# A two-layer streaming encoder on 8 cores: sums of squares on VectorE, modulation columns on TensorE, weights laid out by the host, and a norm spread over the attention's first steps

## The chip, the cores and the metric

The kernel runs on all 8 cores of one Trainium2 chip. Each core computes one of the 8 sequences of the batch, and the cores do not talk to each other. The metric is the device time of one execution in microseconds: that of the slowest core. "Before" is the median of three runs.

## The reference, cut

The model has 1024 features, 2048 tokens a sequence and two layers. Each layer is a token mixer and a squared-ReLU MLP; both normalise their input and their output (RMS norm), and a vector c per sequence gives a shift, a scale and a gate for each.

```
def hybrid_layer(x, c, ...):
    mod = jax.nn.silu(c) @ w_ada + b_ada
    shift_m, scale_m, gate_m, shift_f, scale_f, gate_f = jnp.split(mod, 6, axis=-1)
    h = rmsnorm(x, g_mix_pre) * (1.0 + scale_m[:, None]) + shift_m[:, None]
    z = h @ w_in                          # q, k, v, forget logits, pool, conv, 3 gates
    ...                                   # forgetting attention, pooling, short convolution
    merged = gates[0] * (br_a @ wa) + gates[1] * (br_b @ wb) + gates[2] * (br_c @ wc)
    x = x + gate_m[:, None] * rmsnorm(merged @ w_out, g_mix_post)
    h2 = rmsnorm(x, g_ff_pre) * (1.0 + scale_f[:, None]) + shift_f[:, None]
    y2 = jnp.square(jax.nn.relu(h2 @ w_ff1)) @ w_ff2
    return x + gate_f[:, None] * rmsnorm(y2, g_ff_post)
```

## The kernel before

Activations stand feature-major: 128 partitions hold 128 of the 1024 features (eight chunks, k), the free axis holds tokens, cut into four tiles (t) of 512. Weights are bf16 in SBUF and f32 in HBM; a DMA issued by GpSimd casts on the way. A weight tile has 128 x 4096 elements, and a ring of three slots takes 31 of them per layer in a fixed order (`RING_ORDER`, `next_weights` with its `pieces`, L1472 to L1486): value, key and query weights, two for pooling and convolution, eight for the gates with their branch projection (four pieces each), two for the output projection, and twice (for each half of the tokens, hf) eight for the first MLP matmul and eight for the second. `pieces` cuts them out of the weights' own arrays, so a partition's row of 4096 comes in runs of 128 or 512 elements.

Every engine has its own program, written out by hand, and they meet at semaphores only. The order is a list of units: in `stretch` a unit number u goes from 0 to 221. Units 0 to 37 are the output projection, 38 to 117 and 118 to 181 the two halves of the MLP (64 units of 8 matmuls, then 16 units of 32), 198 to 221 the projections q, k, v of tiles 0 and 1 of the next layer. The same numbers, with l = -1, serve the opening. Side work hangs on these numbers through tables: `SQY_AT` and `SQX_AT` say at which unit ScalarE squares a chunk, `STAT_AT` when TensorE sums squares, `RSTD_AT` when ScalarE makes the reciprocal root, `RES_AT` and `MULT_AT` when VectorE adds the residual or multiplies by the root, `MODU_AT` when ScalarE applies scale and shift and writes H; the `_START` tables are those of the opening. The key "p1" is the norm ahead of the mixer, "f1" that ahead of the MLP, "mix" and "f4" those behind them.

A norm's sum over features is made on TensorE: ScalarE squares a chunk into bf16 (`square_x`, `square_y`, L808), and a matmul with a matrix of ones adds it into a PSUM bank (`x_stats` L521, `y_stats` L530), eight a tile. For the MLP's output `y_stats` puts one such matmul behind each unit of 32 (L726).

The opening: SyncE loads a broadcast of c, vectors, x's tile 0 in two halves, constants, then tiles 1, 2 and 3, one after each of the first three weight tiles has landed (L1619 to L1636). GpSimd waits for half of tile 0 (L1581), then issues four modulation tiles (the shift and scale of layer 0's first norm; the last one in quarters) and value, key and query weights (L1582 to L1585), all on one queue. VectorE makes the 2048 modulation columns by multiplying each weight row with silu(c) and accumulating (`modulation`, L1091, 16 instructions), then ScalarE and VectorE write H of tile 0 (L857, L1423), and TensorE starts with the value units (`v_unit`, L551 and, for 8 forget logits, L554).

The attention (`attention`) has 160 steps of logits (L636, on the diagonal L639 adds the mask), exponential on ScalarE (`probabilities`, L909) and values (`mix_values`, L651). Between them TensorE works through `filling`: tiles 2 and 3 of q, k, v, then pooling and convolution. Tile 3's norm ends here: VectorE's eight products stand in its queue at the end of the stretch (MULT_AT (221, 8), MULT_START (219, 4)), through the two buffers of `xr`, and ScalarE modulates two chunks in each of the steps 0 to 3. `evict_q` (L1172) and its twin on ScalarE (L890, L892) copy the queries out of PSUM; logits(0) waits for them.

## Time and profile before

| | |
|---|---|
| median of 3 runs | 2159.61 us (2156.28 to 2160.1) |
| the profiled execution | 2158.36 us |
| its span on the slowest core (6 of 0 to 7) | 2156.8 us |
| spans of the eight cores | 2150.1 to 2156.8 us |
| TensorE, VectorE, ScalarE, GpSimd busy | 95%, 53%, 49%, 13% of the span |

The span runs from a core's first instruction to its last; the device time has some launch around it. Busy shares are means over stages with different limits, so the argument below takes stages one by one.

### The profile page before, as it was taken

The page shows a single profiled execution, that of the slowest core. Times are in us where ns is not written, and L with a number is a line of the kernel's source. Part 1 is how long each engine was busy: PE and PEld are TensorE (multiplying, and loading weights), DVE is VectorE, ACT ScalarE, POOL GpSimd, SP SyncE. Part 2 cuts the span into 40 slices and gives each one's busy share as a digit, 9 for nine tenths or more (in the row PEclk, how much of TensorE's full clock was granted, in tenths as well). Part 3 has the DMA queues.
Part 4 walks back from the last instruction along what each step waited for, and adds up shares of the span by engine and source line. Part 5 has one row for each costly group of instructions (what it writes and reads, how often), then busy time and mean ns, then how long its engine had stood idle before and what let it go on. Part 6 is the DMA issues. An engine that isn't in the chain of part 4 may idle for free.

```text
span 2156.8 us, 30904 instructions; the slowest of 8 cores (2150.1 to 2156.8 us)
## 1 busy us (share of the span) xinstructions
PE 2038.9 (95%) x9833; PEld 948.5 (44%) x10032; DVE 1137.9 (53%) x1637; ACT 1051.2 (49%) x1791; POOL 273.8 (13%) x270
## 2 busy tenths in 40 slices
PE   0889999999999999999998999999999999999995
PEld 0344444444444444444444444444444444444442
DVE  4366866777577500651047776666757751045204
ACT  2578997222486511452137799822237752133211
POOL 5002122111000010001120112211100001100010
PEclk9999999999999999999999999999999999999998
DMA  9605124979457787697750422175743677759772
GB/s 156 153 1 50 11 21 50 110 95 118 108 118 125 98 76 74 117 184 75 74 98 40 40 21 21 19 101 67 97 119 98 118 118 75 71 109 195 79 78 78
DMA packets 274666, 186.40 MB, mean 86 GB/s; under 512 B 219856, under 2 KB 262992, under 8 KB 267984
## 3 DMA queue, kind: packets, MB, share of 16 engines
q0 software_dynamic: 265360, 123.91, 49.4%
q1 hardware_dynamic: 9152, 60.50, 8.4%
q8 instruction: 89, 1.46, 0.3%
q14 instruction: 65, 0.53, 0.1%
HBM read 283.12 MB, written 25.17 MB: 143 GB/s over the span
## 4 chain that ended last, share of the span: by engine, by line
PE 82%; DVE 5%; DMA 4%; ACT 4%; issue 4%; POOL 0%; DVEq 0%; another core or an unknown queue 0%; ACTq 0%; SPq 0%; POOLq 0%
PE ps L726 20%; PE ps L715 19%; PE ps L674 14%; PE ps L651 5%; PE ps L585 5%; PE ps L636 5%; PE ps L689 5%; PE ps L575 3%; DMA ring<-w_in 2%; PE ps L551 2%; PE ps L704 2%; DMA ring<-w_ff 1%; ACT H L857 1%; DVE xr L1236 1%; PE ps L530 1%
## 5 line engine op out<-in xcount | busy, mean ns | idle before, releaser
L726 PE MATMUL ps<-M,ring 128*128 128x512 bf16 x2007 | 449.3, 379 | 2.3
L715 PE MATMUL ps<-H,ring 128*128 128x512 bf16 x2008 | 445.3, 379 | 5.1 <-DMA ring<-w_ff 2.9
L909 ACT ACTIVATE X<-ps,bias_sb 128x512 bf16<-128x512 f32 (+3 forms) x640 | 366.4, 626 | 37.2 <-PE ps L636 15.6
L674 PE MATMUL ps<-H,ring 128*128 128x512 bf16 x1506 | 359.6, 379 | 2.0 <-ACT Y L995 0.4
L715 PEld LDWEIGHTS ps<-H,ring 128*128 128x128 bf16 x2048 | 200.2, 98 | 244.7 <-issue 4.0
L726 PEld LDWEIGHTS ps<-M,ring 128*128 128x128 bf16 x2048 | 200.4, 98 | 241.6
L995 ACT ACTIVATE Y<-ps 128x512 f32<-128x512 f32 x192 | 113.9, 597 | 294.7 <-PE ps L674 294.6
L1390 DVE TENSOR_TENSOR M<-bias_sb 128x512 bf16<-128x512 f32 x128 | 88.3, 690 | 316.9 <-ACT bias_sb L1021 316.4
L864 ACT ACTIVATE Y<-ps 128x512 f32<-128x512 f32 x100 | 59.2, 592 | 371.3 <-PE ps L726 371.3
L651 PE MATMUL ps<-X,M 128*128 128x512 bf16 (+3 forms) x634 | 220.1, 347 | 11.6 <-ACT X L909 5.5
L674 PEld LDWEIGHTS ps<-H,ring 128*128 128x128 bf16 x1536 | 150.0, 98 | 181.5 <-issue 1.3
L1486 POOL DMA_DIRECT2D ring<-w_ff x64 | 81.7, 1276 | 936.0 <-PE ps L715 428.2
L1354 DVE TENSOR_TENSOR Y<-ps,Y 128x512 f32<-128x512 f32 x192 | 131.5, 689 | 95.6 <-ACT Y L995 95.5
L585 PE MATMUL ps<-H,ring 128*128 128x512 bf16 x496 | 177.4, 379 | 0.5
L636 PE MATMUL ps<-M 128*128 128x512 bf16 (+3 forms) x409 | 139.9, 343 | 4.4 <-ACT M L892 4.1
L575 PE MATMUL ps<-H,ring 128*128 128x512 bf16 x498 | 134.8, 387 | 8.8 <-DMA ring<-w_in 6.5
L1248 DVE RECIPROCAL xr<-ps 64x512 f32<-64x512 f32 x32 | 107.3, 3353 | 43.7 <-PE ps L651 43.3
L1021 ACT ACTIVATE bias_sb<-ps 128x512 f32<-128x512 f32 x128 | 75.9, 593 | 109.0 <-PE ps L715 96.9
L1142 DVE TENSOR_TENSOR Y<-Y,ry 128x512 f32<-128x512 f32 x104 | 71.1, 683 | 107.9 <-ACT ry L840 107.9
L704 PE MATMUL ps<-M,ring 128*128 128x512 bf16 x500 | 116.4, 379 | 0.6
L551 PE MATMUL ps<-ring,H 128*128 128x512 bf16 x246 | 72.8, 389 | 38.5 <-DMA ring<-w_in 33.7
L1390 DVE TENSOR_TENSOR M<-sqy 128x512 bf16<-128x512 f32 x104 | 71.7, 689 | 70.0 <-ACT sqy L1021 69.9
(136 smaller groups left out, 2217.5 us busy)
## 6 DMA issues: line engine op xcount, KB each, us to landing
ring<-w_ff POOLq DMA_DIRECT2D x64, 1024.0 KB, 10.9
X<-w_ada POOLq DMA_DIRECT2D x20, 1024.0 KB, 10.2
ring<-w_in POOLq DMA_DIRECT2D x64, 256.0 KB, 8.7
xmix<-M SPq DMA_DIRECT2D x4, 2048.0 KB, 10.9
xff<-X SPq DMA_DIRECT2D x4, 2048.0 KB, 6.9
X<-xmix SPq DMA_DIRECT2D x4, 2048.0 KB, 14.4
ring<-w_in POOLq DMA_DIRECT2D x6, 1024.0 KB, 22.5
X<-xT SPq DMA_DIRECT2D x4, 1024.0 KB, 12.6
```

The lines of the kernel that those rows point to most:

```text
L551: mv = e.matmul(out[:], lhsT=lhs, rhs=k8(s)[:, k, :], start=k == 0, stop=k == KD - 1)
L575: mm = e.matmul(out[:], lhsT=k8(s)[:, k, c * 128:(c + 1) * 128], rhs=H[:, t, k, :], start=k == 0, stop=k == KD - 1)
L585: mm = e.matmul(out[:], lhsT=k8(s)[:, k, n * 128:(n + 1) * 128], rhs=H[:, t, k, :], start=k == 0, stop=k == KD - 1)
L636: mm = e.matmul(out[:, off:TT], lhsT=kT[:, j // 4, h // 2, j % 4 * 128:(j % 4 + 1) * 128], rhs=q[:, h // 2, off:TT], start=True, stop=not ...
L651: mm = e.matmul(ps[b][:, off:TT], lhsT=V_sb[:, j, h // 2, h % 2 * 64:h % 2 * 64 + 128], rhs=PT[:, n % 8, off:TT], start=j == 0, stop=j == ...
L674: mm = e.matmul(out[:], lhsT=k8(s)[:, k, b * 128:(b + 1) * 128], rhs=H[:, t, k, :], start=k == 0, stop=k == KD - 1)
L704: mm = e.matmul(out[:], lhsT=k8(s)[:, k, c % 4 * 128:(c % 4 + 1) * 128], rhs=merged[:, t, k, :], start=k == 0, stop=k == KD - 1)
L715: mm = e.matmul(out[:], lhsT=k8(s)[:, k, cc * 128:(cc + 1) * 128], rhs=H[:, hf * 2 + tl, k, :], start=k == 0, stop=k == KD - 1)
L726: mm = e.matmul(out[:], lhsT=k32(s)[:, kc, :], rhs=aT(kc, tl), start=kc == 0, stop=kc == 31)
L909: e.activation(out=PT[:, n % 8, off:TT], in_=ps[n % 3][:, off:TT], func=AF.Exp, bias=bias_sb[:, g, h, j:j + 1], scale=0.125).then_inc(bank ...
L1354: e.tensor_tensor(out=out, in0=ps[banks.at(key)][:], in1=gsl[:, i % 4, :], op=ALU.mult).then_inc(banks.release(key), 1)
L1390: e.tensor_tensor(out=aT(kc, tl), in0=relu_of(hf, i), in1=relu_of(hf, i), op=ALU.mult).then_inc(a_ready.sem, a_ready.mark((l, hf, i)))
```

## The change

1. Weights laid out by the host. `pieces` goes; every weight tile is one DMA of contiguous rows from a new input `w_tiles`, the 8 forget columns come from `w_f`, the four opening modulation tiles from `w_ada0`, transposed for use as a matmul's weights.
2. The opening. TensorE makes the four modulation tiles' columns with 128 matmuls of one moving column (`start_columns`), after tile 0's statistics and ahead of the first value unit; VectorE adds the bias. c comes as 128 x 8 (`cT`), first on SyncE's queue. GpSimd waits for that c in place of x. x's tiles 1, 2 and 3 are issued by GpSimd, on the weights' queue: tile 1 between key and query weights, 2 and 3 after all columns are made.
3. Squares of the MLP's output. ScalarE squares chunk 0 into an f32 accumulator (`xr`), chunks 1 to 6 into two f32 buffers that the squared ReLU uses at other times; VectorE adds chunks 1 to 6 (`sum_squares`), the last sum into bf16; chunk 7 is squared into bf16. TensorE adds the sum and chunk 7: two matmuls with ones a tile.
4. Tile 3's first norm. VectorE's products move into the attention's steps 0 to 7, one a step, through four f32 buffers in `sqx`; ScalarE modulates one chunk a step. Its root is due a unit earlier in layer 1's stretch, its statistics a unit earlier in the opening. The first copy of attention sums no longer waits for it.
5. Table entries: tile 2's squares, root and residual behind the mixer two units earlier, tile 1's modulation ahead of the MLP two later.

The diff, cut:

```
-RES_AT = {... ("mix", 2): (41, .75), ...}
+RES_AT = {... ("mix", 2): (39, 0.75), ...}
-SQY_AT = {... ("mix", 2): (30, 1), ...}          RSTD_AT = {... ("mix", 2): 40, ("p1", 3): 220}
+SQY_AT = {... ("mix", 2): (28, 1), ...}          RSTD_AT = {... ("mix", 2): 38, ("p1", 3): 219}
-MULT_AT = {... ("p1", 3): (221, 8)}              MODU_AT = {... ("f1", 1): (32, 2), ...}
+MULT_AT = {...}                                  MODU_AT = {... ("f1", 1): (34, 2), ...}
-SQX_START = {("p1", 1): (198, 2), ("p1", 2): (206, 2), ("p1", 3): (213, 2)}
+SQX_START = {("p1", 1): (198, 2), ("p1", 2): (207, 2), ("p1", 3): (211, 2)}
-STAT_START = {... ("p1", 3): 218}                MULT_START = {... ("p1", 3): (219, 4)}
+STAT_START = {... ("p1", 3): 217}                MULT_START = {...}
...
+            return ("f4", hf * 2 + tl, {KD - 2: 0, KD - 1: KD - 1}[k]) if k >= KD - 2 else None
...
+        sqf = (relus[0], relus[1])
+        sum_bf, last_sq = sqx[:, 0:2, :], sqx[:, 2:4, :]
+        late_products = sqx[:].rearrange("p k t -> p (k t)").bitcast(F32).rearrange("p (n t) -> p n t", n=4)
...
+            def start_columns(n):
+                out, full = open_bank(("m", n), 1 + n)
+                if n == 0:
+                    e.wait_ge(sc_ready.sem, sc_ready[0])
+                if n < 3:
+                    e.wait_ge(mod_in[n].sem, mod_in[n][n])
+                for jj in range(4):
+                    if n == 3:
+                        e.wait_ge(last_start_in[jj].sem, last_start_in[jj][0])
+                    for k in range(KD):
+                        mm = e.matmul(out[:, jj:jj + 1], lhsT=mod_slot(n)[:, jj, k * 128:(k + 1) * 128],
+                                      rhs=scT[:, k:k + 1], start=k == 0, stop=k == KD - 1)
+                mm.then_inc(full, 1)
...
+                if what == "f4" and k == 0:
+                    e.wait_ge(sum_ready.sem, sum_ready[l, t, KD - 2])
+                    e.matmul(ps[b][:], lhsT=ones_bf[:], rhs=sum_bf[:, t % 2, :], start=True, stop=False)
+                    return
+                if what == "f4":
+                    e.wait_ge(sqf_ready.sem, sqf_ready[l, t, k])
+                    e.matmul(ps[b][:], lhsT=ones_bf[:], rhs=last_sq[:, t % 2, :], start=False, stop=True).then_inc(
+                        banks.full[b], 1)
+                    return
...
             x_stats(0, "p1", 0)
+            for n in range(4):
+                start_columns(n)
             stretch(-1, range(U_QKV[0], U_END))
...
+            def square_to_sum(l, t, k):
+                if k == 0:
+                    ...
+                    dst = xr[:, t % 2, :]
+                elif k == KD - 1:
+                    ...
+                    dst = last_sq[:, t % 2, :]
+                else:
+                    dst = sqf[square_slot(l, t, k)]
+                    if len(summed) >= 2:
+                        e.wait_ge(sum_ready.sem, sum_ready[summed[-2]])
+                    summed.append((l, t, k))
+                e.wait_ge(*banks.released(("y2", l, t // 2, k, t % 2)))
+                e.activation(out=dst, in_=y_of("f4", t, k), func=AF.Square).then_inc(
+                    sqf_ready.sem, sqf_ready.mark((l, t, k)))
...
-                    if n < 4:
-                        for k in (2 * n, 2 * n + 1):
-                            modulate(l, "p1", 3, k)
+                    if n < KD:
+                        modulate(l, "p1", 3, n)
...
+            def start_modulation(n):
+                ...
+                e.tensor_tensor(out=mod_sb[:, 0, 4 * g:4 * g + 4], in0=ps[banks.at(key)][:, 0:4],
+                                in1=vec_sb[:, 0, V_BADA + 4 * g:V_BADA + 4 * g + 4], op=ALU.add).then_inc(
+                    banks.release(key), 1)
...
+                if (what, t) == ("p1", 3):
+                    if k >= 4:
+                        e.wait_ge(h_ready.sem, h_ready[nl, what, t, k - 4])
+                    e.tensor_tensor(out=late_products[:, k % 4, :], in0=src[:, k, :], in1=rx[:, 1, :],
+                                    op=ALU.mult).then_inc(xr_ready.sem, xr_ready.mark((nl, what, t, k)))
+                    return
...
                 for n in range(len(STEPS) + 4):
+                    if n < KD:
+                        multiply(l, "p1", 3, n)
...
+            def sum_squares(l, t, k):
+                if k == 0 or k == KD - 1:
+                    return
+                acc = xr[:, t % 2, :]
+                e.wait_ge(sqf_ready.sem, sqf_ready[l, t, k])
+                ...
+                slot = square_slot(l, t, k)
+                e.tensor_tensor(out=sum_bf[:, t % 2, :] if k == KD - 2 else acc, in0=acc, in1=sqf[slot], op=ALU.add).then_inc(
+                    sum_ready.sem, sum_ready.mark((l, t, k)))
...
-                for dst, src in pieces(key, s):
-                    e.dma_start(out=dst, in_=src).then_inc(ring_in[s].sem, ring_in[s].mark(n, 16))
+                e.dma_start(out=ring[:, s, :], in_=w_tiles_d[key[1], tile_no(key)]).then_inc(
+                    ring_in[s].sem, ring_in[s].mark(n, 16))
...
-            e.wait_ge(x_start[0][0].sem, x_start[0][0][0])
+            e.wait_ge(c_in.sem, c_in[0])
             for n in range(4):
                 mod_weights(n)
-            for _ in range(3):
-                next_weights()
+            next_weights()
+            next_weights()
+            first_x(e, 1)
+            next_weights()
             e.memset(wpool_bf[:], 0.0).then_inc(wzero_ready.sem, wzero_ready.mark(0))
             value_ones(0)
             query_zeros(0)
+            e.wait_ge(*banks.filled(("m", 3)))
+            first_x(e, 2)
+            first_x(e, 3)
...
-            e.dma_start(out=c_row[0], in_=c_d.broadcast_to([128, D])).then_inc(c_in.sem, c_in.mark(0, 16))
+            e.dma_start(out=cT_sb[:], in_=cT_d[:, :]).then_inc(c_in.sem, c_in.mark(0, 16))
+            first_x(e, 0)
...
```

## Rows read from the trace of the kernel before

**Rows 1.** The cores: span and mean granted TensorE clock.
```profile
core 5: 2153.0 us, clock 0.993
core 6: 2156.8 us, clock 0.993
```
**Rows 2.** Stretches: us, busy us (instructions) per engine, clock, DMA share, GB/s.
```profile
0.00:53.50 53.50, 4.29 (x8) 0.84 (x8) 26.09 (x50) 12.24 (x17) 27.23 (x29) 1.00 0.96 156
...
757.00:865.00 108.00, 107.47 (x492) 48.92 (x500) 2.06 (x3) 18.37 (x30) 11.82 (x8) 1.00 0.77 74
```
**Rows 3.** Order of time, opening, core 6: start, us, instructions, idle before and its releaser.
```profile
14.14 1.78 POOL L1501 DMA_DIRECT2D Y<-w_ada  x3 [13.44 <-DMA X<-xT]
...
48.38 2.93 ACT L857 ACTIVATE H<-X,mod_sb,der 128x512 bf16<-128x512 f32 x4 [25.70 <-DVE mod_sb L1100]
...
53.55 0.59 PE L551 MATMUL ps<-ring,H 128*128 128x512 bf16 x1 [33.71 <-DMA ring<-w_in]
...
67.17 5.30 PE L575 MATMUL ps<-H,ring 128*128 128x512 bf16 x16 [4.16 <-DMA ring<-w_in]
...
89.94 0.38 PE L551 MATMUL ps<-ring,H 128*128 128x512 bf16 x1 [0.79 <-ACT H L857]
...
116.50 0.38 PE L636 MATMUL ps<-M 128*128 128x512 bf16 x1
```
**Rows 4.** Stretches of the loading, columns as in rows 2.
```profile
0.00:3.00 3.00, 0.00 (x0) 0.00 (x0) 0.32 (x3) 0.00 (x0) 0.20 (x4) 1.00 0.11 15
18.40:45.50 27.10, 1.44 (x3) 0.21 (x2) 21.23 (x37) 3.31 (x5) 22.77 (x18) 1.00 1.08 155
67.10:69.00 1.90, 1.83 (x5) 0.74 (x6) 0.00 (x0) 1.42 (x3) 0.00 (x0) 0.54 1.10 146
80.00:89.00 9.00, 8.61 (x32) 3.49 (x32) 6.43 (x17) 7.17 (x12) 3.50 (x1) 0.81 0.66 234
```
**Rows 5.** Order of time at the attention's heads, TensorE and ScalarE, core 6.
```profile
122.56 0.58 PE L651 MATMUL ps<-X,M 128*128 128x512 bf16 x1 [4.53 <-DVE M L1172]
...
132.24 0.38 PE L651 MATMUL ps<-X,M 128*128 128x512 bf16 x1
...
1151.39 1.52 ACT L857 ACTIVATE H<-xr,mod_sb,der 128x512 bf16<-128x512 f32 x2 [2.17 <-DVE xr L1128]
...
1155.90 0.43 PE L636 MATMUL ps<-M 128*128 128x512 bf16 x1 [4.09 <-ACT M L892]
```
**Rows 6.** Order of time, TensorE, layer 0's attention head, right after its idle time.
```profile
122.94 0.31 PE L636 MATMUL ps<-M 128*128 128x128 bf16 x1
123.04 0.31 PE L639 MATMUL ps<-mneg_bf,ident_bf 128*128 128x128 bf16 x1
```
**Rows 7.** Groups by line and form: busy us, mean ns | idle before, releaser.
```profile
L1361 DVE TENSOR_TENSOR Y<-Y 128x512 f32<-128x512 f32 x64 | 44.3, 692 | 11.4 <-DVE Y L1354 11.4
...
L554 PE MATMUL ps<-wf_bf,H 128*128 128x8 bf16 x256 | 43.5, 170 | 0.9 <-issue 0.2
...
L554 PEld LDWEIGHTS ps<-wf_bf,H 128*128 128x128 bf16 x256 | 24.8, 97 | 2.6
```
**Rows 8.** Order of time, TensorE, layer 0's attention head, core 5.
```profile
119.69 0.58 PE L651 MATMUL ps<-X,M 128*128 128x512 bf16 x1 [4.54 <-DVE M L1172]
```
**Rows 9.** Order of time, TensorE, second MLP matmul, the ones matmuls.
```profile
2105.46 0.38 PE L530 MATMUL ps<-sqy,ones_bf 128*128 128x512 bf16 x1
...
2112.58 0.38 PE L530 MATMUL ps<-sqy,ones_bf 128*128 128x512 bf16 x1
```
**Rows 10.** Groups by line, ScalarE, 116.5 to 133 us: busy us, mean ns | idle.
```profile
L857 ACT ACTIVATE H<-xr,mod_sb,der 128x512 bf16<-128x512 f32 x8 | 6.1, 805 | 0.7 <-DVE xr L1128 0.7
L909 ACT ACTIVATE X<-ps,bias_sb 128x512 bf16<-128x512 f32 (+3 forms) x11 | 5.6, 531 | 1.0 <-PE ps L639 0.9
L928 ACT ACTIVATE xr<-ps 64x512 f32<-64x512 f32 x2 | 1.2, 591 | 0.3 <-PE ps L651 0.2
```
**Rows 11.** Order of time, TensorE, first MLP matmul, layer 0, second half.
```profile
962.83 7.50 PE L715 MATMUL ps<-H,ring 128*128 128x512 bf16 x34 [2.90 <-DMA ring<-w_ff]
```

More of the change, by code:

```diff
@@ L267, with tile_no @@
 RING_ORDER = ring_order()
+TILES = 31
+def tile_no(key):
+    return {"v": 0, "k": 1, "q": 2, "p2": 3, "p4": 5, "p5": 13, "f2": 15, "f3": 23}[key[0]] + (
+        key[-1] if len(key) > 2 else 0)
 RING_NO = {key: n for n, key in enumerate(RING_ORDER)}
@@ L481, in out_place, with square_slot, first_x @@
                 e.wait_ge(x_ready.sem, x_ready[l, "mix", 1, KD - 1])
+        def square_slot(l, t, k):
+            added = [at for at in ff2_order(l, t // 2) if 0 < at[0] < KD - 1]
+            return added.index((k, t % 2)) % 2
+        def first_x(e, t):
+            for half in range(2):
+                k0 = half * 4
+                e.dma_start(out=x_of(0, "p1", t)[:, k0:k0 + 4, :], in_=xT_d[t, :, k0:k0 + 4, :]).then_inc(
+                    x_start[t][half].sem, x_start[t][half].mark(0, 16))
         def tables(l):
@@ L786, in square_x @@
                         e.wait_ge(*banks.filled(last_x_stats[0]))
+                    if (what, t) == ("f1", 0):
+                        e.wait_ge(h_ready.sem, h_ready[nl, "p1", 3, KD - 1])
                     last_x_stats[0] = ("st", nl, what, t)
+                    if what == "p1" and nl > 0 and t % 2 == 0:
+                        e.wait_ge(*banks.filled(("st", nl - 1, "f4", t + 1)))
                 if what == "f1":
@@ L797, in square_y @@
             def square_y(l, what, t, k):
+                if what == "f4":
+                    square_to_sum(l, t, k)
+                    return
                 n = sqy_ready.n
@@ L1112, in modulation @@
                         mod_ready.sem, mod_ready.mark((l, q)))
+            def start_modulation(n):
+                _, g = MODS[n]
+                key = ("m", n)
+                e.wait_ge(*banks.filled(key))
+                if n == 0:
+                    e.wait_ge(vec_in[0].sem, vec_in[0][0])
+                e.tensor_tensor(out=mod_sb[:, 0, 4 * g:4 * g + 4], in0=ps[banks.at(key)][:, 0:4],
+                                in1=vec_sb[:, 0, V_BADA + 4 * g:V_BADA + 4 * g + 4], op=ALU.add).then_inc(
+                    banks.release(key), 1)
+                if n == 1:
+                    e.wait_ge(*banks.released(("m", 0)))
+                    e.wait_ge(*banks.released(key))
+                    e.scalar_tensor_tensor(out=der[:, 0, 0:8], in0=mod_sb[:, 0, 8:16], scalar=1.0,
+                                           in1=vec_sb[:, 0, V_GMPRE:V_GMPRE + 8], op0=ALU.add, op1=ALU.mult).then_inc(
+                        mod_ready.sem, mod_ready.mark((0, 1)))
             products = [None, None]
@@ L1417, in vector_program @@
             for n in range(4):
-                for jj in range(4):
-                    modulation(n, jj)
-            e.wait_ge(mod_ready.sem, mod_ready[0, 0])
+                start_modulation(n)
+            e.wait_ge(mod_ready.sem, mod_ready[0, 1])
+            e.wait_ge(*banks.released(("m", 3)))
             for k in range(1, KD, 2):
@@ L1713, in _fm, with _tile, _tiles @@
     return np.ascontiguousarray(np.asarray(v, np.float32).reshape(-1, 128).T)
+def _tile(w):
+    return w.reshape(-1, 128, w.shape[1]).transpose(1, 0, 2).reshape(128, -1)
+def _tiles(w_in, w_branch, w_out, w_ff1, w_ff2):
+    cols = [w_in[:, c:c + 512] for c in (C_V, C_K, C_Q)]
+    cols += [np.concatenate([w_in[:, p + c * 128:p + (c + 1) * 128] for p in P2_COLS], axis=1) for c in range(2)]
+    cols += [np.concatenate([w_in[:, C_G + b * D + c * 128:C_G + b * D + (c + 1) * 128] for b in range(3)]
+                            + [w_branch[:, c * 128:(c + 1) * 128]], axis=1) for c in range(KD)]
+    cols += [w_out[:, h * 512:(h + 1) * 512] for h in range(2)]
+    cols += [w_ff1[:, g * 512:(g + 1) * 512] for g in range(8)]
+    cols += [w_ff2[:, c * 128:(c + 1) * 128] for c in range(KD)]
+    return np.stack([_tile(w) for w in cols])
 _NC_CACHE = {}
```

129 lines of the change are left out of this document (53 added, 76 removed), and 2 rows, old and new, of the table RSTD_AT.

## The prediction

> **What bounds the kernel now.** I read the cores first: the time is that of the slowest core, and core 6 stands 3.8 us above core 5, the next [rows 1]. The profiled execution took 2158.4 us, 1.6 more than core 6's span; the median of the runs is 1.2 above it, so a sum made on this execution may come out a microsecond low. Then the stretches [rows 2]: where the second MLP matmul runs, TensorE is busy over 99% of the time and VectorE 2%. There a matmul removed is time removed, and VectorE is free. In the first 53.5 us TensorE works 4.3 us while the DMA engines are 0.96 busy. Third, the order of time in the opening [rows 3]: GpSimd issues the modulation columns' weights only when half of x's first tile is there (13.4 us idle); tile 0's H is written from 48.4 us on; TensorE's first value matmul ends a 33.7 us wait for its weights, and a wait of 4.2 us for the key weights follows (a second such one, for the query weights, after it). Behind that wait the granted clock falls to the lower of its two levels, 1.2 GHz [rows 4]: 16 key matmuls take 5.30 us, against 3.45 (16 at 0.216) at 2.4 GHz. The opening is bound by its DMAs. Last the heads of the attention [rows 5]: TensorE idles 4.5 us in layer 0 and 4.1 in layer 1.
>
> **The opening.** How long does each load take? The four modulation tiles come at 155 GB/s landed [rows 4], so 1 MB of bf16, cast from 2 MB, takes 6.8 us. In the new layout every weight tile has the modulation tiles' shape, so 6.8. An x tile, 2 MB uncast, kept the engines 0.66 busy for 9 us at the end of the loading [rows 4]: 5.9 us; I take 6.3. Removed are the 512 KB broadcast of c ahead of x, and GpSimd's wait for x: it now waits for a 4 KB c. Data flows from about 3 us (before it the engines are 0.11 busy), so the value weights are there at 3 + 6.3 (x0) + 0.8 (vectors, constants, the f columns: an allowance) + 27.1 (four tiles) + 6.8 = 44.0 us, against 53.5. On the same GpSimd queue follow key weights 50.8, x1 57.1, query weights 63.9, x2 70.2, x3 76.5.
>
> TensorE must keep up with 128 one-column matmuls, each with its own weight load, which stand ahead of its first value matmul. No row has one. The nearest are the 128-column matmuls at the attention's head, which load weights too: 0.10 us from one to the next at the lower level [rows 6]. From above, a weight load (97 ns) and an 8-column matmul (170 ns) that hide nothing make 0.27 [rows 7]. The DMA's pace is 6.8/32 = 0.21 each. I take 0.10, as both have loads queued back to back: 3.4 us a tile, inside the load. The Trainium skill, "TensorE: Matmul & The Clock Gate", section "LDWEIGHTS (loading the stationary operand)", prices a weight load at its columns over 1.2 GHz, 107 ns; by it the sum is the same, by the unhidden rows the first rival holds. The trace's 97 ns agree with the price, but it hides them behind longer matmuls.
>
> After the last quarter tile (37.2 us) come 8 matmuls (0.8), a small add (0.2) and the modulation, 2.9 us on ScalarE [rows 3]: H at 41.1, before the value weights.
>
> From 44.0: the value units take 9.5 us as now (53.5 to 63.0, where the wait of 4.2 begins [rows 3]); two key units of eight matmuls 3.5: 57.0. Now tile 1's statistics want x1's squares: landing 57.1, four squares and an eviction on ScalarE 2.9 (at 0.59, the copies' mean [rows 10]), so 60.0, a new wait of 3 us, with 1.9 lost at the lower level behind it, as after the key weights now. Then two key units 3.5, statistics and sums 1.0, query 6.9, its weights long there: 73.3. Tile 1 took from 89.9 to 116.5 [rows 3], 26.6 us; its H is in time, as its statistics end at 60.3 and the root and eight products and modulations (0.8 each) are done by 70. So attention starts at 99.9, say 100.5, against 116.5: **-16.0 us** on core 6. Core 5 starts it 2.9 us earlier today (its idle ends at 119.7 where core 6's ends at 122.6 [rows 5, 8]), so -13.1.
>
> **The squares.** In the MLP's output each unit of 32 matmuls is followed by one with the ones matrix: 7.12 us a unit, 33 matmuls of 0.216 [rows 9]. Of eight such matmuls a tile, two stay; 48 go in eight tiles: 48 x 0.216 = **-10.4 us**. Added are 48 VectorE adds at 0.69 us [rows 7], 33 us where it is idle [rows 2]; the squares stay on ScalarE. The new wait, TensorE's for the sum through chunk 6, has eviction, square and add (1.9 us) behind it, hidden by a unit of 6.9. If that cover went, 8 x 1.9 us would come back at most. Near the end of layer 1 the add of step 196 stands ahead of tile 2's residual, but runs while ScalarE makes the root that the residual needs: 0.
>
> **The heads of the attention.** Today eight products of tile 3's norm stand in VectorE's queue ahead of a query eviction, held back by two buffers and by ScalarE, and TensorE waits for that eviction. Moved one to a step, with four buffers, they no longer do. But ScalarE's work stays: eight steps of an exponential (0.53) and a modulation (0.76), two copies (1.2) and the ninth exponential, 12.2 us [rows 10], where TensorE today takes 9.7 for the eight steps it then catches up on. From the first logits to the ninth step's values is 15.7 us now in layer 0 (116.5 to 132.2 [rows 3, 5]), then about 12.5: -3.2. In layer 1 ScalarE waits 2.2 us for VectorE, modulates, makes tile 3's root and only then evicts the query that TensorE waits for [rows 5]. The root (some 1.4 of the 3.0 us between those modulations and the logits; the rest are two copies), one step earlier, fits in that wait: -1.4; the pacing stays. Together **-4.6 us**, between 0 (ScalarE paces as now) and 11 (both waits vanish, 8.6, with some 2.4 at the lower level behind them).
>
> **Edits taken at nothing.** Tile 2's earlier squares and residual and tile 1's later modulation move work by two units of eight matmuls, 3.5 us, on ScalarE and VectorE: -1 to +2 a layer. Fewer DMAs per weight tile: GpSimd's queue is not what TensorE waits for. Faster MLP weights: on core 6 one tile came late and cost 2.9 us [rows 11]; without runs of 512 bytes that goes, **-2.9**, on that core alone.
>
> **Sum.** Core 6: 2156.8 - 16.0 - 10.4 - 4.6 - 2.9 = 2122.9. Core 5: 2153.0 - 13.1 - 10.4 - 4.6 = 2124.9. The slowest of eight lies above; I allow half of today's 3.8, and 1.6 outside the span: 2128.4, say **2128 us**.
>
> **The rivals.**
> - *TensorE's columns set the opening* (0.12). At 0.27 each they end at 17 + 34.6, H follows at 55; tile 0 then takes 25.3 without waits and tile 1 26.6: attention at 107, 2135 us. For it: small matmuls alone are slow in the rows. Against: weight loads are fetched ahead there.
> - *x by GpSimd's queue is slow* (0.12). If bytes landed, not bytes read, set its 155 GB/s, an x tile takes 13.6 us: x3 lands at 98, its statistics and the last query units put attention near 110: 2138 us. Against: with x on SP's queue the same engines land 234 GB/s [rows 4].
> - *Both heads' waits go wholly* (0.10): 11 instead of 4.6, 2122 us.
> - *The saved matmuls come back as waits* (0.06): the sums are late at each tile and ScalarE's squares hold up evictions: 2138 us. The change then does not do what it says.
> - *Slower* (0.03): the columns at over 0.45 us each, ahead of the first value matmul. From there the opening loses what squares and heads give; at 0.6 they end at 94, H comes at 97, attention starts at 149: 2177 us. No row adds up to more than 0.27, so it needs a stall that none shows.
>
> **Numbers.** The forecast keeps 0.57. The range 2115 to 2141 takes in the heads' full gain, an opening 9 us worse and all rivals but the slower. A measurement here cannot tell less than 0.2% (4 us) from no change; only the last case ends there or beyond: faster 0.96, same 0.01, slower 0.03.
>
> **What would show it.** Right: value weights near 44 us with H before them; a wait of some 3 us at tile 1's statistics; the attention's first logits at 98 to 103; 6.91 us a unit in the MLP's output and no wait at its ones matmuls; no idle above 1 us at the head of layer 0, ScalarE busy throughout. Wrong: H after the value weights, x tiles above 7 us in GpSimd's queue, or TensorE waiting for VectorE's sums.

## The result, and the profile after

The changed kernel takes **2127.5 us** (median of 2126.09, 2127.52 and 2130.52) against 2158.4 for the kernel before, timed beside it: ratio **0.986**, 95% interval 0.984 to 0.9879. (Executions in which one die's cores ran at a lower clock are left out here and in every comparison below.) The profiled execution is the one of 2130.52 us. Its cores, by core:

```profile
core 0: 2118.9 us, clock 0.996
...
core 5: 2121.3 us, clock 0.995
core 6: 2129.0 us, clock 0.993
```

Core 5 gained 31.7 us on [rows 1], core 6 27.8. Medians over the eight cores, worked out from the starts of TensorE's lines in the two traces, show where (us):

| | before | after |
|---|---|---|
| first value matmul | 51.8 | 46.1 |
| first logits of layer 0 | 113.3 | 99.7 |
| from there to the ninth step's values | 17.1 | 13.3 |
| each of four stretches of the second MLP matmul (core 5) | 113.3 | 110.7 |
| end of that stretch to layer 1's first logits (core 5) | 52.2 | 50.4 |
| span | 2152.2 | 2121.7 |

**The opening.** The order of time on core 6, which answers to [rows 3] (start, us, instructions, idle before and its releaser; GpSimd, then TensorE, then ScalarE):

```profile
3.74 1.74 POOL L1604 DMA_DIRECT2D Y<-w_ada  x3 [3.04 <-DMA cT_sb<-cT]
```
```profile
20.71 1.03 PE L568 MATMUL ps<-scT,Y 128*128 128x1 bf16 x32
26.07 0.99 PE L568 MATMUL ps<-scT,Y 128*128 128x1 bf16 x32 [4.33 <-DMA Y<-w_ada]
...
39.67 0.35 PE L568 MATMUL ps<-scT,Y 128*128 128x1 bf16 x8 [0.90 <-DMA Y<-w_ada]
45.72 0.59 PE L609 MATMUL ps<-ring,H 128*128 128x512 bf16 x1 [5.70 <-DMA ring<-w_tiles]
```
```profile
40.44 2.93 ACT L947 ACTIVATE H<-X,mod_sb,der 128x512 bf16<-128x512 f32 x4 [16.69 <-DVE mod_sb L1208]
```

GpSimd issues 10.4 us earlier. A tile's 32 column matmuls take 1.0 us, with 4.3 and 5.4 us of waiting for the next tile between them; H ends at 43.4, and the value weights come last.

**The squares** (TensorE, layer 1, core 6, answering to [rows 9]): units of 32 matmuls follow each other, with one ones matmul for the sum (L579) and one for chunk 7 (L583), and no wait at them:

```profile
2085.34 7.07 PE L784 MATMUL ps<-M,ring 128*128 128x512 bf16 x32
2092.24 0.38 PE L583 MATMUL ps<-sqx,ones_bf 128*128 128x512 bf16 x1
2092.46 13.98 PE L784 MATMUL ps<-M,ring 128*128 128x512 bf16 x64
2106.27 0.38 PE L579 MATMUL ps<-sqx,ones_bf 128*128 128x512 bf16 x1
```

**The head of layer 0** (TensorE, core 6, answering to [rows 5]): in place of one idle of 4.53 us for VectorE's eviction stand 0.80 and 0.78 (and a third, 1.00 us), each released by an exponential on ScalarE:

```profile
101.46 0.38 PE L709 MATMUL ps<-X,M 128*128 128x512 bf16 x1 [0.80 <-ACT X L999]
...
106.71 0.38 PE L709 MATMUL ps<-X,M 128*128 128x512 bf16 x1 [0.78 <-ACT X L999]
```

**What is new: core 6.** It stands 6.3 us above the next core, and one stretch makes it so. TensorE, then ScalarE, at the start of layer 0's gates (L1074 is the silu of the broadcast c for the next modulation, L1086 a gate's sigmoid):

```profile
352.21 2.29 PE L732 MATMUL ps<-H,ring 128*128 128x512 bf16 x5 [5.65 <-ACT Y L1086]
```
```profile
347.80 1.28 ACT L1074 ACT_TABLE_LOAD   x1 [10.80 <-DMA X<-c]
349.10 1.06 ACT L1074 ACTIVATE X<-X 128x1024 bf16<-128x1024 f32 x1
350.17 1.28 ACT L1086 ACT_TABLE_LOAD   x1
```

The silu stands in ScalarE's queue ahead of every sigmoid. On core 6 the broadcast landed 11.4 us after its issue, on the others 4.3 to 7.4. TensorE filled its banks and stopped for 5.65 us. Behind that stop the granted clock was 0.50 from 352 to 358 us: the first five matmuls took 2.29 us, 0.43 from one to the next, where eight take 1.89 at a granted 1.00. From the gates' start to the first MLP matmul core 6 needed 295.5 us, the others 286.8 to 288.6. In the other two executions of the median core 6 took 2120.6 and 2121.2 us in all.

### The profile page after: what moved, and what is told of

The parts are those of the page before. It is cut to its first block, busy times and chain, and to the rows that moved or that the text cites. A ratio compares the mean times of both kernels' runs of the same rounds, so it can differ in the third digit from the quotient of the medians.

```text
span 2129.0 us, 31268 instructions; the slowest of 8 cores (2118.9 to 2129.0 us)
## 1 busy us (share of the span) xinstructions
PE 2041.8 (96%) x10112; PEld 947.7 (45%) x10112; DVE 1152.1 (54%) x1655; ACT 1048.5 (49%) x1791; POOL 164.5 (8%) x216
## 4 chain that ended last, share of the span: by engine, by line
PE 88%; DVE 4%; DMA 3%; issue 2%; ACT 2%; POOL 0%; DVEq 0%; ACTq 0%; SPq 0%; POOLq 0%
PE ps L773 21%; PE ps L784 20%; PE ps L732 14%; PE ps L709 5%; PE ps L643 5%; PE ps L694 5%; PE ps L747 5%; PE ps L762 4%; PE ps L633 3%; PE ps L609 2%; DMA ring<-w_tiles 2%; DVE xr L1346 1%; PE ps L554 1%; DMA X<-c 1%; DVE X L1255 1%
## 5 line engine op out<-in xcount | busy, mean ns | idle before, releaser
L773 PE MATMUL ps<-H,ring 128*128 128x512 bf16 x2048 | 446.6, 379 | 0.0
L732 PE MATMUL ps<-H,ring 128*128 128x512 bf16 x1536 | 365.4, 381 | 5.9 <-ACT Y L1086 5.9
L1086 ACT ACTIVATE Y<-ps 128x512 f32<-128x512 f32 x192 | 113.9, 597 | 297.6 <-PE ps L732 297.5
L643 PE MATMUL ps<-H,ring 128*128 128x512 bf16 x512 | 183.5, 379 | 0.0
L1588 POOL DMA_DIRECT2D ring<-w_tiles x94 | 50.0, 533 | 1367.2 <-PE ps L773 440.4
L633 PE MATMUL ps<-H,ring 128*128 128x512 bf16 x512 | 133.8, 379 | 1.9 <-DVE X L1282 1.0
L1516 DVE TENSOR_TENSOR xr<-xr,bias_sb 128x512 f32<-128x512 f32 x21 | 14.5, 693 | 196.0 <-ACT bias_sb L898 196.0
L1112 ACT ACTIVATE sqy<-ps 128x512 f32<-128x512 f32 x104 | 61.7, 594 | 87.1 <-PE ps L773 85.3
## 6 DMA issues: line engine op xcount, KB each, us to landing
xmix<-M SPq DMA_DIRECT2D x4, 2048.0 KB, 10.4
```

What stands on the lines that cost most here:

```text
L633: mm = e.matmul(out[:], lhsT=k8(s)[:, k, c * 128:(c + 1) * 128], rhs=H[:, t, k, :], start=k == 0, stop=k == KD - 1)
L643: mm = e.matmul(out[:], lhsT=k8(s)[:, k, n * 128:(n + 1) * 128], rhs=H[:, t, k, :], start=k == 0, stop=k == KD - 1)
L732: mm = e.matmul(out[:], lhsT=k8(s)[:, k, b * 128:(b + 1) * 128], rhs=H[:, t, k, :], start=k == 0, stop=k == KD - 1)
L773: mm = e.matmul(out[:], lhsT=k8(s)[:, k, cc * 128:(cc + 1) * 128], rhs=H[:, hf * 2 + tl, k, :], start=k == 0, stop=k == KD - 1)
L1112: e.activation(out=relu_of(hf, i), in_=ps[banks.at(key)][:], func=AF.Relu).then_inc(banks.release(key), 1)
```

## The experiments

Each is the changed kernel with one edit; the ninth, tenth and twelfth have two. They ran in three groups, each beside the kernel before; in the last group that kernel's median core took 2154.2 us where it took 2152.2 and 2152.6 in the first two, so the last three experiments are compared with the ninth, which ran with them. Unless said otherwise, a time is the median over the eight cores of the profiled execution, one for each experiment. Experiments 1 and 8, which leave the opening alone, start the attention at 99.7 and 99.5 us, the changed kernel at 99.7; single cores differ by up to 2 us between these three.

**1. The squares summed by TensorE again.**
```
-            return ("f4", hf * 2 + tl, {KD - 2: 0, KD - 1: KD - 1}[k]) if k >= KD - 2 else None
+            return "f4", hf * 2 + tl, k
```
(and in the three programs the branches for the sum taken out)

> The changed kernel, with the squares of the MLP's output summed by eight matmuls with ones a tile again (nothing added on VectorE). Theory: in that stretch TensorE sets the pace, so the 48 matmuls cost their own time and nothing else: each of the four stretches of the second MLP matmul goes from 110.7 us to 110.7 + 12 x 0.216 = 113.3, the median core's span from 2121.7 to 2132.1 (+10.4), no other stage moves by more than 1 us. Rival: the adds, or ScalarE's squares behind them, delay something later (evictions, tile 2's residual): then taking them away gives part of it back, the four stretches still grow by 2.6 each but the span by 5 to 8 only.

Each of the four stretches took 113.3 us (+2.6), the span 2132.9 (+11.2), 10.4 of it there. TensorE on core 5, one ones matmul behind every unit, 7.12 us apart as in [rows 9]:

```profile
2093.08 0.38 PE L577 MATMUL ps<-sqy,ones_bf 128*128 128x512 bf16 x1
2093.29 7.07 PE L773 MATMUL ps<-M,ring 128*128 128x512 bf16 x32
2100.20 0.38 PE L577 MATMUL ps<-sqy,ones_bf 128*128 128x512 bf16 x1
```

The theory holds: nothing of the saved matmuls came back as a wait.

**2. Tile 3's products ahead of the attention again.**
```
+MULT_AT = {... ("p1", 3): (221, 8)}     MULT_START = {... ("p1", 3): (219, 4)}
-                    if n < KD:
-                        multiply(l, "p1", 3, n)
...
-                    if n < KD:
-                        modulate(l, "p1", 3, n)
+                    if n < 4:
+                        for k in (2 * n, 2 * n + 1):
+                            modulate(l, "p1", 3, k)
```

(the products go through `xr`, root and statistics stand at their old units)

> The changed kernel, with tile 3's first norm as before: eight products ahead of the attention in VectorE's queue through two buffers, two modulations a step, the root and the statistics at their old units. Theory: the late products are what shortened the attention's heads. TensorE's idle of about 4.5 us comes back behind layer 0's first logits and one of about 4.1 ahead of layer 1's; the first logits to the ninth step's values take 15.7 to 17 us in layer 0 again, against 13.3; the span grows by 3.4 + 1.2 = 4.6 us (3.5 to 5.5). Rival: ScalarE paced the head before as it does now, and the 3.4 us gained there came from elsewhere (the opening's other order, the clock): then the span grows by 1.5 us or less.

The span grew by 5.4 us: first logits to the ninth step's values took 16.9 us (+3.6), the end of the MLP to layer 1's first logits 1.5 more. Both waits are back, with the releasers of [rows 5] (TensorE, core 5):

```profile
107.12 0.58 PE L709 MATMUL ps<-X,M 128*128 128x512 bf16 x1 [4.54 <-DVE M L1274]
```
```profile
1133.49 0.59 PE L694 MATMUL ps<-M 128*128 128x512 bf16 x1 [3.78 <-ACT M L982]
```

The theory holds.

**3. The columns on VectorE.**
```
-            for n in range(4):
-                start_columns(n)
...
-                start_modulation(n)
+                for jj in range(4):
+                    modulation(n, jj)
...
+            e.dma_start(out=c_row0, in_=c_d.broadcast_to([128, D])).then_inc(c_in.sem, c_in.mark(0, 16))
```

> The changed kernel, with the opening's 16 modulation columns groups made by VectorE again from rows times a broadcast of silu(c) (512 KB more to load, ahead of x; GpSimd still starts on the small c, and the order of all other loads is kept). Theory A, loads set the opening and the columns are hidden either way: the last quarter tile lands at 39.5 + 1.7 (the broadcast's bytes at about 300 GB/s), H is written from 2.9 us behind it to 47, and the value weights land at 45.4 + 1.7 = 47.1, so attention starts 1 to 2.5 us later than 99.7 on core 5. Theory B, TensorE's columns made the shorter opening possible: VectorE's columns fall behind the tiles, H comes 3 us or more behind the value weights, and attention starts 4 to 8 us later.

I had bet on A; it is B. Attention started at 108.3 (+8.6), the span was 2130.4 (+8.7), although the loads hardly moved (on core 5 the value weights landed 0.4 us later). Where it waited (TensorE, core 5), and VectorE's groups of 20 to 54 us (busy, mean ns, idle before):

```profile
53.82 0.59 PE L612 MATMUL ps<-ring,H 128*128 128x512 bf16 x1 [30.45 <-ACT H L948]
```
```profile
L1185 DVE SCALAR_TENSOR_TENSOR Y<-Y,H 128x1024 bf16<-128x1024 bf16 x16 | 18.5, 1221 | 0.0
L1233 DVE TENSOR_TENSOR X<-X,rx 128x512 f32<-128x512 f32 x8 | 4.9, 686 | 24.8 <-ACT rx L931 24.8
```

Eight products of tile 0's norm stand ahead of the columns in VectorE's queue and wait until 26.3 us for x's second half and its root. Then 4.9 and 18.5 us follow without a gap, so H comes at 50.5 to 53.5, seven microseconds behind the weights. I had counted the loads and left VectorE's queue out.

**4. The weights cut out of their own arrays again** (`pieces` and its five inputs back, the four modulation tiles as they are).

> The changed kernel, with the weight tiles and the forget columns cut from the weights' own arrays again (runs of 128 or 512 elements; the four modulation tiles stay as the host lays them). Theory: short runs are slow to load. The value weights land 7.9 us behind the last quarter tile, not 5.9, and the key and query weights take 1 to 2 us more each, so attention starts 3 to 5 us later and the median core's span is 3 to 5 us longer; the MLP loses nothing on most cores and up to 3 us on single cores where a tile comes late. Rival: only the bytes count (2 MB read either way): attention starts within 0.7 us of 99.7 on core 5, and the span grows by less than 1.

Between the two: the first value matmul came 1.4 us later, attention 1.3, the span was 1.9 longer. The short runs are slow to load: behind what stands ahead of them in the queue, value, key and query weights took 7.3, 7.5 and 7.6 us, against 6.1, 6.3 and 6.1 in the changed kernel, but only 1.3 us of that reached the attention. TensorE's wait for the value weights, behind the last quarter tile's columns (core 5):

```profile
39.72 0.35 PE L571 MATMUL ps<-scT,Y 128*128 128x1 bf16 x8 [0.97 <-DMA Y<-w_ada]
47.96 0.58 PE L612 MATMUL ps<-ring,H 128*128 128x512 bf16 x1 [7.88 <-DMA ring<-w_in]
```

In the MLP four of eight cores waited 0.8 to 1.8 us in all for late tiles, three of them where core 6 did in [rows 11]; with the host's layout no core does, in twelve profiles.

**5. GpSimd waits for half of x's first tile again.**
```
-            e.wait_ge(c_in.sem, c_in[0])
+            e.wait_ge(x_start[0][0].sem, x_start[0][0][0])
```

> The changed kernel, with GpSimd waiting for half of x's first tile again (not for the small c) before it issues the modulation tiles. Theory: the opening is bound by bytes, so a later issue of the weights is partly made good by x landing sooner: half of x alone lands near 6 us instead of 8, GpSimd starts some 2.5 us later, all of x is there by 11 us instead of 15 to 18, and the value weights land 1 to 2 us later than 45.9 on core 5; attention starts 0.5 to 2 us later. Rival: the queue's start sets the end, and the whole delay comes back: value weights and attention 3 us later or more.

Nothing on the median: attention at 99.65, span 2120.9 (-0.7), though GpSimd started at 9.0 us on core 5 instead of 4.0. x's second half landed at 11.9 there instead of 15.1. On core 5 itself the value weights and the attention came 1.6 us later, but without this edit, in experiment 1, that core's attention is as late (101.2), so I read no cost from it. The queue's start does not set the end; that the bytes do fits this, and is not shown beyond it.

**6. x's tiles 1 to 3 by SyncE again.**
```
-            first_x(e, 1)
...
-            first_x(e, 2)
-            first_x(e, 3)
...
+            for t, what in ((1, "v"), (2, "k"), (3, "q")):
+                n = RING_NO[what, 0]
+                e.wait_ge(ring_in[n % RING].sem, ring_in[n % RING][n])
+                ...
+                first_x(e, t)
```

> The changed kernel, with x's tiles 1, 2 and 3 issued by SyncE again, each after one weight tile has landed, as before the change. Theory: then tile 1 shares the engines with the key weights and tile 2 with the query weights, which land later: the key weights near 57 instead of 52.4 and TensorE waits about 4 us for them as it did before; attention starts 3 to 6 us later than 99.7 on core 5. Rival: the same bytes cross in the same time and only the order differs: attention starts within 1 us.

Attention came 7.6 us later, more than the theory, and by another way: the key weights were not late at all (52.0 on core 5), x's tile 1 was (63.9 instead of 58.6 in full), as it now shares the engines with the key and query weights. TensorE, core 5, tile 1's statistics:

```profile
60.70 0.90 PE L554 MATMUL ps<-sqx,ones_bf 128*128 128x512 bf16 x2 [2.64 <-ACT sqx L860]
...
64.79 1.11 PE L554 MATMUL ps<-sqx,ones_bf 128*128 128x512 bf16 x2 [1.47 <-ACT sqx L860]
```

Between 58 and 70 us TensorE ran 18 matmuls at a granted clock of 0.72, in the changed kernel 59 at 1.00 (stretches; us, busy us and instructions of PE, PEld, DVE, ACT, POOL, clock, DMA share, GB/s):

```profile
58.00:70.00 12.00, 6.70 (x18) 2.03 (x18) 0.00 (x0) 7.39 (x15) 0.00 (x0) 0.72 1.02 313
```
```profile
58.00:70.00 12.00, 12.00 (x59) 5.67 (x58) 5.42 (x9) 9.59 (x18) 0.00 (x0) 1.00 1.00 274
```

**7. Each column matmul eight times over.**
```
-                    for k in range(KD):
-                        mm = e.matmul(out[:, jj:jj + 1], ...
+                    for r in range(8):
+                        for k in range(KD):
+                            mm = e.matmul(out[:, jj:jj + 1], ...
```

> The changed kernel, with each of the 128 column matmuls issued eight times over (same result, each group starts anew), so that a column costs what eight do. Theory: a one-column matmul with its weights costs 0.031 us, as the trace of the changed kernel shows, and that price holds; 256 of them take 8.0 us a tile against loads of 6.4 us, so the columns now set the opening: from the first tile's landing at 18.3 and the second half of x's statistics near 20 they end at 20 + 4 x 8 = 52, H is written by 55.5, TensorE's first value matmul comes at 55 to 56 instead of 46, and attention starts 8 to 10 us later than 99.7 on core 5 (the rival of the prediction that priced a column at 0.27). Rival: 0.031 us is the price after a wait only, and in a longer row TensorE goes at half of it: 4 us a tile, hidden in the loads but for the last quarter's, and attention starts 0 to 2 us later.

Neither: attention came 26.5 us later, the time was 2152.2 us (ratio to before 0.9975, 0.9964 to 0.9987). TensorE, core 5:

```profile
18.83 5.58 PE L569 MATMUL ps<-scT,Y 128*128 128x1 bf16 x204 [0.26 <-DMA Y<-w_ada]
27.35 3.55 PE L569 MATMUL ps<-scT,Y 128*128 128x1 bf16 x128 [2.94 <-issue]
33.80 3.57 PE L569 MATMUL ps<-scT,Y 128*128 128x1 bf16 x128 [2.90 <-issue]
41.37 3.54 PE L569 MATMUL ps<-scT,Y 128*128 128x1 bf16 x127 [4.00 <-issue]
...
62.10 5.26 PE L569 MATMUL ps<-scT,Y 128*128 128x1 bf16 x182 [3.18 <-issue]
```

A matmul with its load takes 0.027 us from one to the next, the same as in the changed kernel's groups of 32. But after every 128 of them (256 instructions) TensorE stands for 2.9 to 4 us, and what it lacks is named issue: no semaphore holds it. The page's table of queues, of the changed kernel and of this one (packets, MB, share):

```profile
q8 instruction: 90, 1.47, 0.3%
```
```profile
q8 instruction: 97, 1.59, 0.3%
```

896 more pairs are 1792 instructions; seven more packets make 256 instructions a packet. TensorE runs out of instructions. It does so only beside the loads: the last 182 pairs on core 5 follow each other without a pause, and there the DMA engines are 0.16 busy from 62 to 64 us and idle to 67, against 1.04 from 20 to 40 us.

**8. The silu behind the gates of two token tiles.**
```
-                silu_c(l + 1)
                 for c in range(KD):
                     for t in range(NT if c < KD - 1 else 2):
+                        if (c, t) == (0, 2):
+                            silu_c(l + 1)
```

> The changed kernel, with ScalarE's silu of the broadcast c moved from the gates' start behind the gates of the first two token tiles, some 16 us later. Theory: the wait of 5.65 us at the gates of layer 0 on core 6 came from c's broadcast landing 11.4 us after its issue (4 to 7.4 us on the other cores), ahead of every sigmoid in ScalarE's queue. Behind 16 us of gates no core waits for it, so no idle of TensorE stands at the first gates beside the 0.62 us for VectorE's product; the median core's span stays within 1 us of 2121.7 and no core's gates take more than 255.5 us (core 6 took 263.7). Rival: the silu's tables (1.28 us each) and its 1.06 us in the middle of the gates hold up the sigmoids, or VectorE's columns wait for it: the gates get longer by 1 us or more on every core.

The theory holds: from the gates' start to the first MLP matmul every core took 286.8 to 286.9 us (the changed kernel 286.8 to 295.5), the span of the median core was 2121.4. ScalarE, core 6: the silu needs no wait, and TensorE has none for a sigmoid behind it.

```profile
351.34 0.60 ACT L1086 ACTIVATE Y<-ps 128x512 f32<-128x512 f32 x1 [1.84 <-PE ps L732]
351.95 1.28 ACT L1074 ACT_TABLE_LOAD   x1
```

Times 2123.45 to 2124.9 (ratio to before 0.9843, 0.9827 to 0.9858). It removes a tail that falls on single cores: in the eleven profiles without this edit the longest stretch of the eight cores is 287.0 to 295.5 us. But the times do not show the gain, as experiment 5, without the edit and in the same group, took 2123.44 to 2125.32; its longest stretch was 288.4 us.

**9. The edits of 5 and 8 together.**

> The changed kernel with two edits that lost nothing alone: ScalarE's silu of c behind the gates of the first two token tiles, and GpSimd waiting for half of x's first tile ahead of the modulation tiles. Theory: the second is worth nothing (attention starts at 99.7 within 0.7 us, as alone), the first takes away the waits at the gates: the median core's span is 2121 within 1 us, the slowest core within 2.5 us of it, the time 2123 to 2125 against 2126 to 2130 of the changed kernel. Rival: x there earlier lets tile 0's products and H come earlier, which is worth another 1 to 2 us on every core once the gates do not wait: 2121 to 2122.

Every core's stretch of the gates was again 286.8 to 286.9 us. But attention started at 101.5, the span was 2123.0 and the times 2125.93 to 2129.45 (ratio 0.9854, 0.9837 to 0.9872). The kernel before was 1.6 us slower in this group too, so I see no gain over 8 and no loss that I could name. Of the versions run, 5 and 8 are the fastest, and their times (medians 2124.6 and 2124.5) do not tell them apart.

**10. The columns of experiment 3, two tiles of them ahead of the products.**
```
             for n in range(4):
+                if n == 2:
+                    for k in range(KD):
+                        multiply(0, "p1", 0, k)
                 for jj in range(4):
```

> The modulation columns on VectorE (as in the experiment on the columns), but with the eight products of tile 0's norm behind the columns of the second modulation tile, not ahead of all. Theory: VectorE's own work sets H there, and its start was held up by the products, which wait for the second half of x: with the columns first, 16 of them at 1.15 us and eight products at 0.61 follow the first tile's landing near 20.4 with 1.7 us of wait between, so H is written from 45.5 to 48.5 instead of 50.5 to 53.4, the first value matmul comes near 48.5 instead of 53.8 on core 5, and attention starts 2 to 3.5 us later than the changed kernel's 99.6 (median core), not 8. Rival: the order counts for nothing, since the last quarter tile and the 18 us of columns set the end either way: attention within 1 us of the other column experiment's.

Attention came 7.7 us after the ninth's. But the columns did not start near 20.4; they began at 27.6, behind another wait (VectorE, core 5):

```profile
27.57 1.23 DVE L1185 SCALAR_TENSOR_TENSOR Y<-Y,H 128x1024 bf16<-128x1024 bf16 x1 [26.10 <-DMA vec_sb<-vecs]
```

The vectors stand behind x in SyncE's queue. So the experiment does not tell the order from the work; both runs show some 24 us of VectorE work in one piece that starts at 26 to 28. With the vectors first it was not tried.

**11. Each column matmul four times over** (as 7, with 4).

> The changed kernel, with each column matmul issued four times over: 128 matmuls with their weight loads a modulation tile. In the experiment with eight, 128 matmuls took 3.5 us and a pause of about 3 us (named issue) followed each, with one 16 KB packet on the instruction queue in each pause. Theory: TensorE's instructions come 256 at a time and the next block is fetched only when the last is used up, wherever that falls: each tile pays 3.5 + 3 us against a load of 6.4, so rows of 2.5 to 3.5 us named issue stand in three or four places of the columns, H is late by what the last of them leaves, and attention starts 1 to 4 us later than 99.6. Rival: the next block is fetched while TensorE waits for the next tile; no row named issue stands there, H moves by 0.6 us, is still ahead of the value weights, and attention starts within 0.7 us.

The pauses are there, but shorter (cores 0 and 1 have one each), and attention came only 0.7 us after the ninth's, the rival's figure. TensorE, core 2:

```profile
26.38 2.17 PE L569 MATMUL ps<-scT,Y 128*128 128x1 bf16 x76 [2.83 <-DMA Y<-w_ada]
29.63 1.54 PE L569 MATMUL ps<-scT,Y 128*128 128x1 bf16 x52 [1.08 <-issue]
32.75 2.14 PE L569 MATMUL ps<-scT,Y 128*128 128x1 bf16 x75 [1.58 <-DMA Y<-w_ada]
35.69 3.26 PE L569 MATMUL ps<-scT,Y 128*128 128x1 bf16 x117 [0.80 <-issue]
...
42.81 1.60 PE L569 MATMUL ps<-scT,Y 128*128 128x1 bf16 x54 [2.72 <-issue]
```

The breaks stand 128 matmuls apart wherever that falls. But the theory's half about the fetch fails: the record of the instruction queue has a packet that starts at 26.7 us, while TensorE is still at work on the block before (it stops at 28.55). So a block is asked for ahead of need and comes too late. In experiment 7 the packets start 6.4 to 7.6 us apart while the loads run, twice what 128 of these matmuls take. When the packet comes is alike in both: behind a pause, TensorE enters a block of 128, and the next packet starts 3.2 to 6.3 us later on every core while weights load, 1.1 to 1.3 us later where they have all but landed (the last blocks of experiment 7). That fits a fetch one block ahead which the loads delay.

**12. The broadcast of c ahead of x, GpSimd waiting for x** (the broadcast is read by nothing).
```
+            e.dma_start(out=c_row0, in_=c_d.broadcast_to([128, D])).then_inc(c0_in.sem, c0_in.mark(0, 16))
             first_x(e, 0)
```

> The changed kernel, with GpSimd waiting for half of x again and the 512 KB broadcast of c loaded ahead of x (into a buffer that nothing reads; the columns stay on TensorE). Theory: neither costs anything alone (the wait for x: nothing; the broadcast without the wait: 0.4 us on the value weights), but together they do, as before the change: the broadcast delays x, x delays the weights, and in that time fewer bytes cross: GpSimd starts 3 to 4 us later than 9 us, the value weights land 2.5 to 4 us later than 46 to 47.5, and attention starts 2.5 to 4 us later than 99.6. Rival: bytes set the end whatever waits for what: 512 KB are worth 1.5 us at most, and attention starts 0 to 1.5 us later.

GpSimd started at 12.2 us on core 5, near the 14.1 of [rows 3], and attention 1.0 us after the ninth's: the rival, if weakly, as single cores of the two runs differ by -2.9 to +2.4 us. Against the changed kernel's 99.7, in another group, it is 2.8, the theory's figure; but 1.8 of that the ninth has too.

## Why the prediction was right, and which of its steps were not

**The time** came out as forecast, 2127.5 for 2128. The sum under it was 3.6 us too high on core 5 (2124.9 for 2121.3) and 6.1 too low on core 6 (2122.9 for 2129.0), and the allowance for the slowest core hid the second. That the total came within 1 us is in part luck.

**The opening**: -16.0 on core 6 was -17.4, -13.1 on core 5 was -13.9. Its order was as forecast, H ahead of the value weights, and experiments 3 and 7 show what it costs when H comes last. But the reason in the text was only half of it. I credited the bytes, the shorter weight tiles and the earlier issue; the earlier issue is worth nothing (5), c's bytes with x's wait 1.0 (12), the host's layout 1.3 (4), x on GpSimd's queue 7.6 (6) and the columns on TensorE 8.6 (3, with VectorE's products ahead of its columns; what another order would leave is not shown). These add up to more than 13.6, since each edit undone alone lays bare a wait that the others also cover. Sizes within it: a column matmul was priced at 0.10 us and took 0.031 (32 in 0.99), harmlessly. x and the modulation tiles shared the engines: on core 6 the last quarter tile landed at 39.5 us, not 37.2, and the value weights at 45.4, not 44.0. **The wait that was forecast at tile 1's statistics failed**: 3 us with 1.9 behind it, measured none on three cores, 6 among them, and 0.3 to 0.9 us on the others. The value units started 1.7 us late and went at half pace for 5 us, so TensorE reached the statistics at 59.3, not 57.0, when x was there. A wait of 1.7 us stands later, at tile 1's first value unit, for VectorE's running sum of the forget gates. Experiment 6 shows the forecast wait as soon as x is late. The sum for core 6 is near because misses cancel: 4.9 us of it never came, but the value units ended 2.3 later than summed and the new wait cost 1.7.

**The squares**: -10.4 was -10.4, and experiment 1 gives it back. The new wait behind eviction, square and add stayed hidden.

**The heads**: -4.6 against 5.4 in experiment 2, of which 3.6 and 1.5 are the heads'. Layer 0 is paced by ScalarE, as forecast: 13.3 us from the first logits to the ninth step's values for 12.5, with no idle above 1.0 us. On core 6 that is 2.4 of the 3.2 forecast; it stood at 15.7 before, the median at 17.1.

**Late MLP weights**: the 2.9 us went, and experiment 4 has such waits again, though smaller.

**The table entries**, taken at -1 to +2 us a layer, were not undone by an experiment. In the traces two waits of 0.3 us for ScalarE's squares ahead of the MLP are gone in each layer, and from the gates' start to the first MLP matmul the cores without a wait for c need 286.8 us instead of 287.7.

**The step that failed on core 6** is that no other wait would come: c's second broadcast landed late and cost 8.7 us on one core (5.65 of idle, the rest at the lower pace behind it). In other runs other cores show it (in experiment 11, core 1: landed 9.5 us after its issue, a wait of 3.7, 293.5 us). The silu stood ahead of the gates before, too, but there the broadcast landed in 4.0 to 6.5 us, and no core waited over 0.71 us for it. What the change did alter is what follows: before, the next weight tile was issued in four pieces up to 2.9 us behind the broadcast and two modulation tiles 3.8 and 4.3 us behind it; now all three loads are issued within 1.4 us. With the pieces back (4) it took 3.8 to 5.8 us; with whole tiles ten of twelve profiles have a core above 6.6. So the "fewer DMAs per weight tile", taken at nothing because TensorE does not wait for GpSimd's queue, may have brought this wait. That is not shown: layer 1's broadcast has the same loads behind it, and with whole tiles it never took over 6.3 us. Why a broadcast takes 4 or 11 us stays open.

**The rivals**: the columns do set the opening, but only from a price that experiment 7 made: 1024 matmuls from 18.8 to 67.4 us, 0.38 for each of the 128 that are needed, cost 26.5 us and left the kernel 0.25% below the one before. The last rival put the point of no gain at 0.45. x by GpSimd's queue took 6 us a tile (70.9 to 76.8 on core 5 for the last), not 13.6. The two on the heads and on the saved matmuls did not come.

## What to carry to other kernels

Before crediting a shorter opening to its loads, write down every engine's queue up to the first dependent matmul: here the engine that would have been late (VectorE, 23 us of work in one piece) did not show as the bound in the old trace, where the weights were later still. On several cores the slowest sets the time, so a load whose landing varies must not stand ahead of an in-order engine's work; move its consumer back until the worst landing is covered. Small matmuls are cheap, but count their instructions as well as their time: beside full DMA engines a long row of them outruns the fetch.

## What the runs showed of the hardware

- **One-column matmuls**, each with its own 128 x 128 weights, go at 0.027 us from one to the next (32 in 0.99, 128 in 3.55). The Trainium skill, "TensorE: Matmul & The Clock Gate", section "Wait — 56ns, not 53.3ns?", says that start to start never falls below about 25 ns; by that the trace agrees. The 107 ns of the Trainium skill, the same page, section "LDWEIGHTS (loading the stationary operand)", cited in the prediction, would make 3.4 us a tile; the trace has 1.0, so there the measurement decides.
- **Instructions arrive 256 at a time.** In the rows shown, short instructions stop for 0.8 to 4 us at a block's end while the DMA engines are full (7, 11), and run on without a stop once these are idle (7). The Trainium skill, "Runtime: NRT & Kernel Launch", section "Instruction fetch mechanics", tells of blocks of 16 KiB, fetched while the current page runs and mostly hidden. The block's size agrees with the seven packets, and the packet that starts ahead of need with the fetch; the hiding does not hold here beside the loads.
- **A granted clock of 1.00 can stand over half pace**: behind an idle of 5.7 us, pairs of a value and a forget matmul came 0.45 us apart from 45.7 to 50.7 us, and 0.24 from 51.0 on; the stretch's clock reads 1.00 for both. The first is near the pace at the lower level (1.2 GHz; 0.43 for a matmul at a granted 0.50 on core 6's gates).
